# Transposing a decoder layer's normalised input with the DMA engines, with eight rotating PSUM banks

**Trace summary.** One profiled execution on the slowest core, in us unless ns is written; L12 is line 12 of the kernel. 1 busy time (PEld: TensorE's weight loads), 2 busy tenths in 40 slices (PEclk: granted clock), 3 DMA queues, 4 the chain that ended last, 5 costly groups with the idle time before them and its releaser, 6 DMA issues.

```text
span 616.1 us, 12819 instructions; the slowest of 8 cores (608.2 to 616.1 us)
## 1 busy us (share of the span) xinstructions
PE 530.2 (86%) x4313; PEld 277.2 (45%) x4313; DVE 403.4 (65%) x616; ACT 294.0 (48%) x389; POOL 310.1 (50%) x301
## 2 busy tenths in 40 slices
PE   0048959789989999998999999999999999998980
PEld 0043445336544555444543654455445554553430
DVE  3893646158986756683576657776668575636887
ACT  2333337353656374735564384537463747245040
POOL 8030234105839571857069454946385618541594
PEclk9999879799999999998999999999999999999995
DMA  8999999717131662147201831164215221453023
GB/s 159 197 167 166 210 232 189 131 36 242 36 103 70 170 211 35 69 126 223 64 36 62 259 109 29 62 203 176 36 69 185 93 35 69 128 219 69 35 102 137
DMA packets 42834, 76.22 MB, mean 124 GB/s; under 512 B 4593, under 2 KB 26737, under 8 KB 42642
## 3 DMA queue, kind: packets, MB, share of 16 engines
q1 hardware_dynamic: 32882, 59.74, 32.0%
q0 software_dynamic: 9888, 15.66, 16.3%
HBM read 64.57 MB, written 16.78 MB: 132 GB/s over the span
## 4 chain that ended last, share of the span: by engine, by line
PE 75%; DVE 9%; issue 7%; DMA 4%; ACT 3%; SPq 2%; DVEq 0%; ACTq 0%
PE pF L402 44%; PE pF L470 14%; PE pF L424 6%; PE pF L447 4%; DVE wconv L930 2%; DMA xin<-x 2%; PE pF L471 2%; PE pT L389 2%; DMA v<-vsrc 1%; PE pF L436 1%; PE pF L433 1%; DVE arena L781 1%; ACT hT L576 1%; SPq L311 1%; PE pF L456 1%
## 5 line engine op out<-in xcount | busy, mean ns | idle before, releaser
L402 PE MATMUL pF<-hT,win 128*128 128x512 bf16 x1280 | 290.0, 387 | 12.4 <-DVE arena L966 6.4
L402 PEld LDWEIGHTS pF<-hT,win 128*128 128x128 bf16 x1280 | 125.4, 99 | 166.0 <-issue 26.3
L470 PE MATMUL pF<-wout,arena 128*128 128x512 bf16 x448 | 105.8, 379 | 0.0
L1117 POOL TENSOR_TENSOR scr<-ubuf 128x527 f32<-128x527 f32 x32 | 37.4, 1168 | 77.6 <-ACT ubuf L591 46.0
L1145 POOL TENSOR_TENSOR fball<-fball,gpbt 128x1024 f32<-128x1024 f32 x28 | 65.9, 2355 | 9.4 <-ACT fball L626 8.6
L626 ACT ACTIVATE fball<-fball,fstat 128x1024 f32<-128x1024 f32 x28 | 34.7, 1239 | 74.1 <-DVE fstat L868 74.1
L1147 POOL TENSOR_TENSOR fball<-fball,gpbt 128x1024 f32<-128x1024 f32 x28 | 65.9, 2355 | 4.0
L562 ACT ACTIVATE xn<-xin,lstat 128x1024 bf16<-128x1024 f32 x30 | 37.2, 1241 | 62.0 <-DVE lstat L763 62.0
L470 PEld LDWEIGHTS pF<-wout,arena 128*128 128x128 bf16 x448 | 43.3, 98 | 50.0
L772 DVE SCALAR_TENSOR_TENSOR vsrc<-pF,colt,arena 128x512 bf16<-128x512 f32 x32 | 36.1, 1151 | 34.2 <-PE pF L402 17.4
L853 DVE SCALAR_TENSOR_TENSOR fball<-fball,pF 128x512 f32<-128x512 f32 x56 | 38.4, 686 | 26.5 <-PE pF L471 25.5
(11 more groups left out here) (134 smaller groups left out, 709.9 us busy)
## 6 DMA issues: line engine op xcount, KB each, us to landing
xin<-x SPq DMA_DIRECT2D x33, 512.0 KB, 8.5
fball<-x SPq DMA_DIRECT2D x30, 512.0 KB, 8.6
y<-fball SPq DMA_DIRECT2D x28, 512.0 KB, 2.8
win<-w_in POOLq DMA_DIRECT2D x5, 1024.0 KB, 55.0
v<-vsrc SPq DMA_DIRECT2D x64, 68.0 KB, 2.6
arena<-arena SPq DMA_DIRECT2D x64, 64.0 KB, 2.4
wout<-w_ada POOLq DMA_DIRECT2D x4, 512.0 KB, 18.8
arena<-w_ada POOLq DMA_DIRECT2D x4, 512.0 KB, 28.9
```

The lines of the kernel that those rows point to most:

```text
L402: ins = e.matmul(bk[:], lhsT=win[:, kc, m * 128:(m + 1) * 128], rhs=hT[:, kc, :], start=(kc == 0), stop=(kc == 7))
L470: e.matmul(bk[:], lhsT=lhs, rhs=wout[:, kc, h * 512:(h + 1) * 512], start=(kc == 0), stop=False)
L1117: ins = e.tensor_tensor(out=a[:, 1:W], in0=src[:, 1:W], in1=src[:, 0:W - 1], op=ALU.add)
```

**Starting point.**

| | before |
|---|---|
| median of 3 runs | 620.47 us (619.92 to 621.08) |
| profiled execution | 617.61 us, span of the profiled core 616.1 us |
| PE busy | 530.2 us, 86% of the span |
| DVE / ACT / POOL busy | 403.4 / 294.0 / 310.1 us |
| chain that ended last | PE 75%, DVE 9%, issue 7%, DMA 4%, ACT 3% |
| granted TensorE clock, mean | 0.969 |
| 301.4 to 318.7 us (one tile boundary) | PE busy throughout, DVE 11.54 us, ACT 8.84 us, DMA share 0.20 |

**Task.**

```python
mod = silu(c) @ w_ada + b_ada
shift, scale, gate = split(mod, 3)
h = layer_norm(x) * (1 + scale) + shift
u_a, z_a, glu_b, z_b = split(h @ w_in + b_in)      # 512, 512, 1024, 512 columns
y_a = silu(z_a) * ls * group_linear(causal_multi_pool(u_a) - u_a)
v   = glu_b[..., :512] * sigmoid(glu_b[..., 512:])
v   = silu(layer_norm(causal_depthwise_conv31(v)) * g + b)
y_b = (v @ w_pw + b_pw) * silu(z_b)
y   = concat(y_a, y_b) @ w_out + b_out
out = layer_norm(alpha * x + gate * y) * ln_post_g + ln_post_b
```

**Patch.** For tiles k >= 2, ScalarE's queue issues four DMA transposes from `xn` straight into `hT` once zb of the tile before is done, and VectorE modulates `hT` in place, after the fifth of the eight residuals. TensorE's transposes remain for the first two tiles; those of the second begin ahead of the last zb group. The two `pT` tiles become banks 6 and 7 of the rotation from tile 1 on. In the last tile four output projections go ahead of za and of the statistics, and the other four before the pointwise matmuls. GpSimd computes the negated mean times rstd (`nm`) that VectorE computed. Two of the eight filter products at the start go behind the first modulation, and the loads of three input blocks move from SyncE's queue into GpSimd's, between two weight loads.

```diff
 # order of the groups (the tensor queue follows it)
+        order += [(kind, k, j) for kind in ("u", "cv") for j in range(4)]
+        if k == NT - 1:
+            order += [("op", b, 0), ("op", b, 1)]
+        order += [("za", k, j) for j in range(4)]
+        if k == NT - 1:
+            order += [("op", b, 2), ("op", b, 3)]
         order += [("st", k, 0)]
...
-            order += [("op", b, i) for i in range(4)]
+            order += [("op", b, i) for i in range(4, 8)]
             order += [("pw", k, j) for j in range(4)] + [("gl", k, j) for j in range(4)]
-            order += [("op", b, i) for i in range(4, 8)]
             order += [("op", k, i) for i in range(8)]
 # banks
-        pT = [ps("pT%d" % i, [128, 1024], BF16) for i in range(2)]
-        NB = 6
-        pF = [ps("pF%d" % i, [128, 512], F32) for i in range(NB)]
+        pF = [ps("pF%d" % i, [128, 512], F32) for i in range(8)]
+        pT = [pF[6 + i][:].bitcast(BF16) for i in range(2)]
+        first = groups.index(("sig", 1, 0))
+        turn = [6, 7] + [(first + i) % 6 for i in range(6)]
+        place = {g: n % 6 if n < first else turn[(n - first) % 8] for n, g in enumerate(groups)}
 # tensor queue
                 for j in range(4):
+                    if k == 0 and j == 3:
+                        transposes(1, 0)
+                        transposes(1, 1)
                     in_proj("zb", k, j, 16 + j)
...
-                    transposes(k + 1, 0)
-                    transposes(k + 1, 1)
-                    out_proj(b, 0)
-                    out_proj(b, 1)
-                    transposes(k + 1, 2)
-                    transposes(k + 1, 3)
-                    for i in range(2, 8):
+                    for i in range(8):
                         out_proj(b, i)
 # scalar queue
+            def h_transpose(k):
+                e.wait_ge(S["ip"], 20 * k)
+                e.wait_ge(S["xn"], 5 + 4 * k)
+                for s in range(NSUB):
+                    e.dma_start_transpose(out=hT[:, :, s * 128:(s + 1) * 128],
+                                          in_=xn[:, s, :]).then_inc(S["d_ht"], 16)
...
-                    for c in range(4):
-                        h_out(k + 1, c)
-                    if b >= 0:
+                    if k == 0:
+                        for c in range(8):
+                            h_out(k + 1, c)
+                    else:
+                        h_transpose(k + 1)
                         final(4 * b)
-                    for c in range(4, 8):
-                        h_out(k + 1, c)
 # vector queue
+            def modulate(k):
+                e.wait_ge(S["d_ht"], 64 * (k - 1))
+                for c in range(8):
+                    e.tensor_scalar(out=hT[:, c, :], in0=hT[:, c, :], scalar1=modcol[:, 8 + c:9 + c],
+                                    scalar2=modcol[:, c:c + 1], op0=ALU.mult, op1=ALU.add).then_inc(S["ht"], 1)
...
-            for i in range(3, 8):
+            for i in range(3, 6):
                 conv_weights(i)
...
+            conv_weights(6)
+            conv_weights(7)
...
                     for i in range(8):
                         residual(b, i)
-                        if i in (3, 5):
-                            nm_f(4 * b + (i - 3) // 2)
-                    nm_f(4 * b + 2)
+                        if i == 4:
+                            modulate(k + 1)
```

More of the change, by code:

```diff
@@ L47 @@
     "d_win0", "d_win1", "d_win2", "d_win3", "d_win4", "d_wpool", "d_wpw", "d_gpb", "d_wout",
[1 row of a table removed]
+    "d_v8", "d_cn", "d_ht",
     "trh", "tr", "mod", "gmod", "iph", "ip", "cv", "st", "pw", "gl", "op",
@@ L57 @@
     "dchain",
-    "identf", "l_rs", "halou", "halov", "wsum", "f_rs", "aff", "pchain",
+    "identf", "halou", "halov", "wsum", "f_rs", "aff", "pchain",
 )
@@ L78, in pf_groups @@
             order += [("pw", b, j) for j in range(4)] + [("gl", b, j) for j in range(4)]
-        order += [(kind, k, j) for kind in ("u", "cv", "za") for j in range(4)]
+        order += [(kind, k, j) for kind in ("u", "cv") for j in range(4)]
[4 more added lines that the diff above has]
+            order += [("op", b, 2), ("op", b, 3)]
         order += [("st", k, 0)]
@@ L209, in build_nc @@
         rep = yb.rearrange("p a b -> p (a b)")[:, 0:D].rearrange("p (c n) -> p c n", n=128)
-        pT = [ps("pT%d" % i, [128, 1024], BF16) for i in range(2)]
-        NB = 6
-        pF = [ps("pF%d" % i, [128, 512], F32) for i in range(NB)]
+        pF = [ps("pF%d" % i, [128, 512], F32) for i in range(8)]
+        pT = [pF[6 + i][:].bitcast(BF16) for i in range(2)]
         groups = pf_groups()
-        place = {g: n for n, g in enumerate(groups)}
+        first = groups.index(("sig", 1, 0))
+        turn = [6, 7] + [(first + i) % 6 for i in range(6)]
+        place = {g: n % 6 if n < first else turn[(n - first) % 8] for n, g in enumerate(groups)}
+        last_in = {}
+        before = {}
+        for g in groups:
+            before[g] = last_in.get(place[g])
+            last_in[place[g]] = g
         def bank(kind, k, i):
-            return pF[place[kind, k, i] % NB]
+            return pF[place[kind, k, i]]
         def col(c, n=1):
@@ L246, in xslot @@
             last = None if m < 3 else n - 5 if m < 6 else n - 3
-            return xin[r][:], lst[r], lmv[r], lve[r], lrs[r], lnm[r], "d_xin%d" % r, 16 * (m // 3 + 1), last
+            sem, cnt = ("d_xs%d" % r, 16) if m // 3 == 1 else ("d_xin%d" % r, 16 * max(1, m // 3))
+            return xin[r][:], lst[r], lmv[r], lve[r], lrs[r], lnm[r], sem, cnt, last
         def fslot(n):
@@ L323, in sp @@
                 load_x(n)
[L325 to L328, removed]
             for k in range(NT):
@@ L368, in take @@
             def take(kind, k, i):
-                n = place[kind, k, i]
-                if n >= NB:
-                    sem, count = freed_by(groups[n - NB])
+                if before[kind, k, i] is not None:
+                    sem, count = freed_by(before[kind, k, i])
                     e.wait_ge(S[sem], count)
-                return pF[n % NB]
+                return bank(kind, k, i)
             def transposes(k, q):
@@ L524, in pe @@
                     conv(k, i)
+                if k == NT - 1:
+                    out_proj(b, 0)
+                    out_proj(b, 1)
                 for j in range(4):
                     in_proj("za", k, j, 4 + j)
+                if k == NT - 1:
+                    out_proj(b, 2)
+                    out_proj(b, 3)
                 stats(k)
                 for j in range(4):
+                    if k == 0 and j == 3:
+                        transposes(1, 0)
+                        transposes(1, 1)
                     in_proj("zb", k, j, 16 + j)
                 if k == 0:
-                    for q in range(4):
-                        transposes(1, q)
+                    transposes(1, 2)
+                    transposes(1, 3)
                 elif k < NT - 1:
-                    transposes(k + 1, 0)
-                    transposes(k + 1, 1)
-                    out_proj(b, 0)
-                    out_proj(b, 1)
-                    transposes(k + 1, 2)
-                    transposes(k + 1, 3)
-                    for i in range(2, 8):
+                    for i in range(8):
                         out_proj(b, i)
                 else:
-                    for i in range(4):
+                    for i in range(4, 8):
                         out_proj(b, i)
@@ L547, in pe @@
                         group_linear(k, g)
-                    for i in range(4, 8):
-                        out_proj(b, i)
                     for i in range(8):
@@ L558, in norm_x @@
                 dst = xnh if n == 0 else xn[:, (n - 1) % 4, :]
-                if n > 4:
-                    e.wait_ge(S["tr"], 4 * ((n - 1) // 4))
+                t = (n - 1) // 4
+                if t == 1 or t == 2:
+                    e.wait_ge(S["tr"], 4 * t)
+                elif t > 2:
+                    e.wait_ge(S["d_ht"], 64 * (t - 2))
                 e.wait_ge(S["l_nm"], n + 1)
@@ L713, in act @@
                 else:
+                    final(4 * b)
                     for j in range(4):
                         lnv_out(k, j)
-                    final(4 * b)
                 if b >= 0:
@@ L755, in nm_x @@
                 np_ = HL if n == 0 else 128
[L756 to L761, removed]
-                e.wait_ge(S["l_mv"], n + 1)
-                e.scalar_tensor_tensor(out=nm[0:np_, :], in0=mv[0:np_, 0:1], scalar=-1.0,
-                                       in1=rs[0:np_, :], op0=ALU.mult, op1=ALU.mult).then_inc(S["l_nm"], 1)
+                e.wait_ge(S["l_ve"], n + 1)
+                chain(e.reciprocal(out=rs[0:np_, :], in_=ve_[0:np_, :]))
+                chained()
+                e.wait_ge(S["l_mv"], n + 1)
+                e.tensor_scalar(out=nm[0:np_, :], in0=mv[0:np_, 0:1], scalar1=rs[0:np_, :], scalar2=-1.0,
+                                op0=ALU.mult, op1=ALU.mult).then_inc(S["l_nm"], 1)
```

(59 more changed lines are left out.)

**After the run.** The edit cost 0.91% of the run time.

| | before | after |
|---|---|---|
| median of 6 runs | 620.46 us | 625.0 us (624.02 to 628.19) |
| ratio to before | | 1.0091, 95% interval 1.0069 to 1.0113 |
| profiled execution, and span of its slowest core | 617.61, 616.1 us | 624.02, 622.4 us |
| granted clock, mean of that core | 0.969 | 0.943 |

The account below looks back on a forecast made before the run. The prediction took TensorE to bound the kernel where the change acts. Its terms, 10.7 + 1.7 (transposes' waits for ScalarE's evictions) + 3.3 + 2.9 + 2 = 20.6 us, gave 601 us, range 591 to 617.

Parts of the forecast that it names:

- The failed step: At each reworked tile boundary: the modulation on VectorE was priced at 2.7 us, from rows at the start of the kernel.
- VectorE's last three residuals: At the tile boundary: VectorE waits for the transfers ahead of these residuals, which eight banks should absorb; no size given.
- The adverse case: At six boundaries: transfers take some 18 us, TensorE stalls 5.9 us each, 35 us in all, kernel about 635 us; slower 0.15.
- the 12 us that the prediction allowed: At the boundary: the stretch without transposes lasts 15.5 us, so the transfers must land within about 12 us; thought likelier than not.
- The saving of 1.78 us of transposes for each tile: On TensorE, six tiles from the third on: transposes leave the path, 6 x 1.78 = 10.7 us.
- The eight banks: At the group linear: two more banks let it start without waiting for VectorE's ya evictions, 3.3 us.
- The earlier start: At the start: two of eight filter products move behind the first modulation; first projection at most 2.9 us earlier.
- The last tile: In the last tile: four output projections ahead of the statistics let VectorE reach the last residuals without a backlog; 2 us.

**Why the prediction was wrong.**

The prediction was 601 us, faster; measured were 625.0 us, slower than before by 0.9%. The main cause is one collision: at each of six tile boundaries VectorE's modulation of `hT` runs at the same time as two tensor-tensor steps of GpSimd of about 2.35 us each, and takes 4.7 to 6.9 us instead of 2.7 us. With those two steps held back until the modulation has ended, and nothing else changed, the kernel took 597.52 us: 26 to 27 us less.

1. **The failed step.** The prediction priced the modulation at 2.7 us from eight instructions at the start of the kernel, where GpSimd did no such work beside them. At the boundaries instructions of 0.40 us grew to up to 2.58 us. The change moved the modulation into the stretch in which GpSimd scales and shifts the output rows, and the prediction asked only whether VectorE's last three residuals could wait, not what runs beside the modulation. VectorE's residual steps, which read one operand from PSUM, and its statistics steps took 0.67 to 0.70 us beside the same GpSimd steps as elsewhere, so not every VectorE instruction suffers. The Trainium skill's page "SBUF — State Buffer", section "Who interferes with whom", says that VectorE's two-port modes and GpSimd share a pair of SBUF ports which the first to come holds for a whole instruction, while the other blocks. This case's trace agrees: at one boundary the first GpSimd step, begun while a modulation instruction ran, took 2.50 us instead of 2.35 us, and the two instructions that were held up ended 0.15 us after the two GpSimd steps. In which mode the modulation ran, no run here shows.

2. **The price of a wait was left out.** TensorE finished its last output projection at 378.57 us in one boundary and waited until 381.64 us. Behind the wait its granted clock was 0.50, and 64 matmuls took 16.88 us instead of 13.98 us. On the slowest core the six waits sum to 17.9 us; the first 64 matmuls behind them took 1.4 to 2.9 us longer each time, 12 us in all. So a wait of 3 us cost some 5 us. Other cores lost less: on them 16 of 42 waits were followed by 64 matmuls in 13.97 us, the full clock, and one had tiles of 64.05 to 65.6 us. With TensorE kept busy over the wait by 15 matmuls without use, the clock stayed at 1.00 and the 64 matmuls at 13.98 us. That kernel took 620.2 us, by its ratio only some 3 us less than the changed one: gaps within the convolution that no run explains, 8.1 us on the slowest core, and the lower clock behind them took back most of it.

3. **What was right.** The adverse case named transfers that land too late, after 18 us, a figure for which it had no row. On the slowest core they did not: from first issue to last landing the four took 9.0 to 11.7 us at the six boundaries, inside the 12 us that the prediction allowed. On two other cores they did, once each: at the first of the six boundaries they took 15.3 and 17.8 us, and TensorE waited 7.2 and 7.7 us there. The adverse case had the right place and, by luck, nearly the right sum (a stall of 6 us for each tile), but in the main the wrong owner. The saving of 1.78 us of transposes for each tile is real: a tile took 62.8 us with the transposes on TensorE and 61.0 us with the transfers and no collision.

4. **Mis-sized terms.** The eight banks were priced at 3.3 us from the waits of the group linear alone. With all but the transposes as changed, a tile took 62.8 instead of 64.15 us, 1.35 us each and 8.1 us for six. Before, TensorE was busy for 63.26 of the 64.15 us, now for 62.80 of 62.80 us: three gaps closed, 0.89 us, the two of the group linear and one of 0.28 us ahead of the projection behind it. The other 0.46 us fits the 0.16 us by which the next matmul begins before the last has ended where there is no gap (64 matmuls take 13.98 us, and the next group begins after 13.81 us), three times. In all that kernel took 608.04 us, 1.7% less than before. The earlier start was to give 2.9 us: the first projection came at 47.3 instead of 48.1 us, because VectorE was done with the first modulation at 45.0 us, but the DMA load of the projection's weights, for which TensorE now waited 5.8 us, was not. The last tile was to give 2 us: instead of a shorter path, TensorE got a new wait of 2.9 us for the last `ya` evictions beside the old one for the convolution's norm (3.2 us). From its first projection to the end the last tile took 104.8 us before, and 103.1 us with all but the transposes as changed (slowest cores; in the mean of all cores 0.9 us less). The sum of the terms, 20.6 us, is close to what the kernel with GpSimd held back gained, 3.4% or 20.8 us; that is partly luck, since the banks gave more than their term and the start and the last tile less.

The bill, on the slowest core: without the collision a tile takes 61.0 us; 3.0 to 3.1 us of wait, the 0.16 us of overlap that a wait costs, and 1.7 or 2.9 us of lower clock make it 65.8 to 67.2 us, as measured. Before, a quiet tile took 64.15 us. The gain of 3.15 us per tile was there, and 4.8 to 6.2 us were paid for it.

**What to carry to other kernels.**

A price read from a row holds for the company in which it was measured: when work moves to another engine, look at what the neighbours run in the new place, here GpSimd's tensor-tensor steps beside short SBUF-to-SBUF instructions of VectorE. A TensorE that has run without a gap can pay for a short wait twice, once as the wait and once at the lower clock behind it: on the slowest core it did at all six boundaries, on the other cores at 26 of 42. And before a change is given up, look for the one wait that eats it: here one added wait on GpSimd, which did not bound the kernel, turned 0.9% slower into 3.4% faster.

**What the runs showed that I had not expected.**

- Of a queue of VectorE instructions hardly any slips in between two GpSimd steps that follow closely: with 0.14 us between the steps (377.13 to 377.27 us), one of the eight got through there and the next was held up again. The eight ended 6.88 us after they began, 2.67 us of work and 4.2 us of standing.
- A transposing transfer of 128 x 1024 in bf16 (256 KB) kept ScalarE's queue 1.2 to 2.9 us in its issue, and four of them, 1.05 MB, took 11.1 us from the first issue to the last landing at the boundary shown, 94 GB/s. The Trainium skill's page "DMA: Bandwidth & Descriptors", section "Latency and other measured facts", gives an effective 261 GB/s for DMA transposes with a non-contiguous middle dimension, measured on one kernel; the measurement here is lower, counts the issue, and shares the DMA engines with other transfers (145 GB/s in all).
- In each run TensorE stops, for 0.3 to 4.5 us, in the middle of the convolution's short matmuls, without a releaser in the profile. Before, with the matmuls without use, and with the transposes back on TensorE it does so on all eight cores in one and the same tile, in the changed kernel on four cores. Each of the 59 such stops in the five traces ends 2.2 to 3.6 us after a transfer of the DMA queue `instruction`, q8, has begun (16 KB each; part 3 of the page after lists 35 of them, 0.57 MB). In tiles two to eight of all cores and traces, 113 passes through the convolution had such a transfer in them or just before, and 59 of these a stop; of the 167 passes without one, none had a stop. So TensorE most likely waits there for its next instructions; no experiment here has tested it.
